# Splitting a stage's second unit of weights one stage earlier, sums of squares on TensorE, and the memory's norm found once

**Trace summary.** How to read it: one execution, slowest core, us unless ns; L and a number is a source line. 1 busy time by engine, 2 the same in 40 slices (tenths; PEclk the granted TensorE clock), 3 DMA queues, 4 the chain that set the end, 5 groups by cost and what they waited for, 6 DMA issues and landing times. The chain is left out here.

```text
span 4183.9 us, 46830 instructions
## 1 busy us (share of the span) xinstructions
PE 3945.1 (94%) x18372; PEld 3138.4 (75%) x18372; DVE 2293.3 (55%) x3157; ACT 1412.3 (34%) x1770; POOL 4.5 (0%) x13
## 2 busy tenths in 40 slices
PE   7999997989999999998798999979999999889998
PEld 5888853987888888774597888843677888777886
DVE  5334756555334444575665444577746764547763
ACT  3322421333322332341232332234243542334541
POOL 0000000000000000000000000000000000000000
PEclk9999998999999999999898999979999999899999
DMA  3222210002222322221001222300222222222222
GB/s 116 99 87 101 91 61 0 1 21 98 93 88 93 110 90 90 99 71 51 1 1 56 95 92 91 103 21 1 91 81 91 95 90 86 92 91 91 90 93 78
DMA packets 51510, 312.54 MB, mean 75 GB/s; under 512 B 6190, under 2 KB 6896, under 8 KB 23348
## 3 DMA queue, kind: packets, MB, share of 16 engines
q1 hardware_dynamic: 51380, 310.77, 21.7%
HBM read 308.65 MB, written 2.10 MB: 74 GB/s over the span
## 5 line engine op out<-in xcount | busy, mean ns | idle before, releaser
L145 PE MATMUL bank<-hidden_hi,w_hi 128*128 128x512 f32 x2688 | 1056.5, 393 | 50.5 <-DVE w_lo L179 30.2
L146 PE MATMUL bank<-hidden_lo,w_hi 128*128 128x512 f32 x2688 | 1052.1, 391 | 0.0
L147 PE MATMUL bank<-hidden_hi,w_lo 128*128 128x512 f32 x2688 | 1051.2, 391 | 0.0
L244 DVE TENSOR_TENSOR w_lo<-w_raw,w_hi 128x2048 fp32r<-128x2048 f32 (+1 forms) x290 | 600.4, 2071 | 449.1 <-ACT w_hi L239 379.4
L239 ACT ACTIVATE w_hi<-w_raw 128x2048 fp32r<-128x2048 f32 (+1 forms) x274 | 471.5, 1721 | 592.3 <-PE bank L147 546.7
L145 PEld LDWEIGHTS bank<-hidden_hi,w_hi 128*128 128x128 f32 x2688 | 508.3, 189 | 172.3 <-issue 29.2
L147 PEld LDWEIGHTS bank<-hidden_hi,w_lo 128*128 128x128 f32 x2688 | 508.3, 189 | 107.0
L146 PEld LDWEIGHTS bank<-hidden_lo,w_hi 128*128 128x128 f32 x2688 | 508.4, 189 | 104.8
L145 PE MATMUL bank<-ffn_act_hi,w_hi 128*128 128x512 f32 x704 | 273.9, 389 | 0.0
L146 PE MATMUL bank<-ffn_act_lo,w_hi 128*128 128x512 f32 x704 | 273.9, 389 | 0.0
L147 PE MATMUL bank<-ffn_act_hi,w_lo 128*128 128x512 f32 x704 | 273.9, 389 | 0.0
(11 more groups left out here) (414 smaller groups left out, 5543.3 us busy)
## 6 DMA issues: line engine op xcount, KB each, us to landing
w_raw<-in_w_gu SPq DMA_DIRECT2D x132, 1024.0 KB, 4.8
w_raw<-in_w_down SPq DMA_DIRECT2D x96, 704.0 KB, 4.0
w_raw<-in_w_in SPq DMA_DIRECT2D x28, 1024.0 KB, 4.8
w_raw<-in_w_xattn SPq DMA_DIRECT2D x24, 1024.0 KB, 4.8
w_raw<-in_w_out SPq DMA_DIRECT2D x8, 1024.0 KB, 4.8
w_raw<-in_w_xattn_o SPq DMA_DIRECT2D x8, 1024.0 KB, 4.8
hyena_dft<-in_c_dft SPq DMA_DIRECT2D x6, 1024.0 KB, 10.3
w_raw<-in_w_qkv SPq DMA_DIRECT2D x6, 1024.0 KB, 4.9
```

Of the source, the lines that this page charges most:

```text
L145: nc.tensor.matmul(out, w_hi, x_hi, start=start, stop=False)
L146: nc.tensor.matmul(out, w_hi, x_lo, start=False, stop=False)
L147: return nc.tensor.matmul(out, w_lo, x_hi, start=False, stop=stop)
L244: nc.vector.tensor_tensor(self.lo[:, slot, 0:width], self.raw[:, slot, 0:width], self.hi[:, slot, 0:width].bitcast(F32), ALU.subtract)\
```

**Timings so far.**

| what | value |
|---|---|
| time, median of 3 runs | 4185.41 us (4179.85 to 4186.41) |
| profiled execution: its time / its span | 4185.87 us / 4183.9 us |
| mean granted TensorE clock | 0.968 |
| TensorE busy | 3945.1 us, 94% |
| VectorE busy | 2293.3 us, 55% |
| ScalarE busy | 1412.3 us, 34% |
| split of slot 1 at a stage's start, ScalarE (L232) | 16 times, median 1917 ns |
| the mean of squares by TensorE (L264) | 24 records for 12 products, median 590 ns, two overlapping ones for each product |

**Reference program.**

```python
def rmsnorm(x, gain):
    y = x * rsqrt(mean(x * x, -1) + 1e-6)
    return y * gain

# first block, for i in 0, 1
x = x + 0.5 * swiglu(rmsnorm(x, ffn1_norm[i]), ...)     # 1024 -> 2816 -> 1024
x = x + concat(deltanet(...), hyena(...)) @ w_out[i]    # from rmsnorm(x, mix_norm[i]) @ w_in[i]
x = x + 0.5 * swiglu(rmsnorm(x, ffn2_norm[i]), ...)
x = rmsnorm(x, final_norm)
# second block, for i in 0, 1
x = x + (attention if i == 0 else pool_mixer)(rmsnorm(x, ...))
x = x + memory_cross_attention(rmsnorm(x, xattn_norm[i]), rmsnorm(mem, mem_norm[i]), ...)  # mem: 256 x 1024
x = x + conv_gated_ffn(rmsnorm(x, ffn_norm[i]), ...)
return rmsnorm(x, final_norm)
```

**Change tried.**

- `Early.split_act` and `split_dve` take a slot; `second_act` and `second_dve` split slot 1 at the end of the preceding stage, for next stages of the kinds "pairs" and "rows" (eleven stages). A stage whose early part has a kind no longer splits slot 1 at its start; the others (the out projections) do so still.
- Opening stage: the first unit of weights is loaded after two tiles of x and split after two tiles of `h`; ScalarE makes the squares of all eight tiles, and TensorE sums them by eight products with the mean matrix.
- Pool stage: TensorE sums the squares in the same way; VectorE's sums go, and the first split comes one tile earlier.
- Cross attention: the memory's inverse root is found in the first layer only (one Square on ScalarE, one reduction on VectorE) and kept in `mem_rinv`; the second layer reuses it.

```diff
-    def split_act(self, act, S, used=None):
+    def split_act(self, act, S, used=None, slot=0):
...
+    def second_act(self, act, S, used=None):
+        if self.kind in ("pairs", "rows"):
+            self.split_act(act, S, used, 1)
+
+    def second_dve(self, dve, S):
+        if self.kind in ("pairs", "rows"):
+            self.split_dve(dve, S, 1)
...
     def begin_act(self, act, nc, S):
         act.sem_inc(S.sem("w_hi0"), 1)
+        if self.early.kind is not None:
+            act.sem_inc(S.sem("w_hi1"), 1)
+            return
...
     def begin_dve(self, dve, nc, S):
         dve.sem_inc(S.sem("w_split0"), 1)
+        if self.early.kind is not None:
+            dve.sem_inc(S.sem("w_split1"), 1)
+        else:
+            self.split_dve(dve, nc, S, 1, 0)
...
# out_stage and ffn, at the end of ScalarE's and VectorE's part
+            then.second_act(act, S, (S.sem("w_used1"), turns))
+            then.second_dve(dve, S)
...
# cross attention, TensorE
-                pe.wait_ge(S.sem("mem_squares"), 1)
-                token_squares_pe(nc, m, mssq, 0).then_inc(mnorm.sem("mean_square"), 1)
+                if i == 0:
+                    pe.wait_ge(S.sem("mem_squares"), 1)
+                    token_squares_pe(nc, m, mssq, 0).then_inc(mnorm.sem("mean_square"), 1)
...
# cross attention, VectorE
-                for k in range(KD):
-                    if k == KD // 2:
-                        scaled_out(0, 0)
-                        ring.split_dve(dve, nc, S, 0, 1)
-                    steps.then_wait(nc.vector.tensor_tensor(msq[:, 0:MEM], mem[:, k, :], mem[:, k, :], ALU.mult))
-                    last = nc.vector.tensor_tensor(mssq[:, 0:MEM], mssq[:, 0:MEM], msq[:, 0:MEM], ALU.add)
-                    if k < KD - 1:
-                        steps.then_wait(last)
-                last.then_inc(S.sem("mem_squares"), 1)
+                if i == 0:
+                    steps.then_wait(nc.vector.memset(mssq[:, MEM:T], 0.0))
+                    dve.wait_ge(S.sem("mem_squared"), 1)
+                    nc.vector.tensor_reduce(mssq[:, 0:MEM], msq[:, :, :].rearrange("p k t -> p t k"), AXIS.X, ALU.add)\
+                        .then_inc(S.sem("mem_squares"), 1)
+                else:
+                    dve.wait_ge(S.sem("mem_loaded"), 16)
+                scaled_out(0, 0)
+                ring.split_dve(dve, nc, S, 0, 1)
+                if i == 0:
+                    dve.wait_ge(mnorm.sem("rms"), 1)
+                    refine_rsqrt(nc, steps, m.mem_rinv[:, 0:TT], m.rms[:, 0:TT], m.bank[7][:, 0:TT], m.rtmp[:, 0:TT])
...
# pool stage, TensorE
+            def mean_squares(tiles):
+                for d in tiles:
+                    pe.wait_ge(S.sem("squared"), d + 1)
+                    nc.tensor.matmul(m.bank[7][:, :], m.mean[:, :], m.normed[:, d % 2, :], start=(d == 0),
+                                     stop=(d == KD - 1)).then_inc(S.sem("summed"), 1)
...
+                if g:
+                    mean_squares((2 * g - 2, 2 * g - 1))
+            then.products(pe, S, lambda: mean_squares((KD - 2, KD - 1)))
...
# pool stage, VectorE
-                dve.wait_ge(S.sem("squared"), d + 1)
-                nc.vector.tensor_tensor(m.ssq[:, :], m.ssq[:, :], m.normed[:, d % 2, :], ALU.add)\
-                    .then_inc(S.sem("summed" if d < KD - 1 else "squares"), 1)
...
-                if d == KD - 3:
+                if d == KD // 2:
                     then.split_dve(dve, S)
+            then.second_dve(dve, S)
...
# opening stage, SyncE and VectorE
-            for k in range(0, KD, 2):
+            sp.dma_start(m.x[:, 0:2, :], io["x_t"][:, 0:2, :]).then_inc(S.sem("x_loaded0"), 16)
+            sp.dma_start(m.w_raw[:, 0, :], then.src[then.first]).then_inc(then.loaded[0], 16)
+            for k in range(2, KD, 2):
...
-                square_dve(nc, m, steps, k, S.sem("squares") if k == KD - 1 else None)
                 hidden_dve(dve, nc, m, S, k, gain)
-            then.split_dve(dve, S)
+                if k == 1:
+                    then.split_dve(dve, S)
+            then.second_dve(dve, S)
```

More of the change, by code:

```diff
@@ L169, in load, with split_dve, products @@
             sp.dma_start(self.m.w_raw[:, slot, :], self.src[self.first + slot]).then_inc(self.loaded[slot], 16)
-    def split_act(self, act, S, used=None):
+    def split_act(self, act, S, used=None, slot=0):
         if used is not None:
             act.wait_ge(*used)
[L174 to L182, removed]
+        act.wait_ge(self.loaded[slot], 16)
+        self.nc.scalar.activation(self.m.w_hi[:, slot, :], self.m.w_raw[:, slot, :], ACT.Copy)\
+            .then_inc(S.sem("next_hi"), 1)
+    def split_dve(self, dve, S, slot=0):
+        dve.wait_ge(S.sem("next_hi"), slot + 1)
+        self.nc.vector.tensor_tensor(self.m.w_lo[:, slot, :], self.m.w_raw[:, slot, :],
+                                     self.m.w_hi[:, slot, :].bitcast(F32), ALU.subtract)\
+            .then_inc(S.sem("next_split"), 1)
+    def second_act(self, act, S, used=None):
[4 more added lines that the diff above has]
+            self.split_dve(dve, S, 1)
+    def products(self, pe, S, mean=None):
         nc, m = self.nc, self.m
@@ L192, in products @@
                              start=(k == 0), stop=False)
-            pe.wait_ge(S.sem("squares"), 1)
-            mean_square(nc, m)
+            if mean is None:
+                pe.wait_ge(S.sem("squares"), 1)
+                mean_square(nc, m)
+            else:
+                mean()
         elif self.kind == "rows":
@@ L373, in _ @@
             steps = Steps(dve, S.sem("dve_steps"))
+            free_banks(dve, S)
             ring.begin_dve(dve, nc, S)
-            free_banks(dve, S)
-            ring.split_dve(dve, nc, S, 1, 0)
             if renorm is not None:
@@ L494, in _ @@
                         .then_inc(S.sem("inner_squared"), 1)
+            if then is not None:
+                then.second_act(act, S, (S.sem("w_used1"), turns + KD))
         @S.block.vector
@@ L944, in cross_attention @@
             mem_hi = place("mem_hi", [P, KD, MEM], F32R)
+            lo_at = place.at
             mem_lo = place("mem_lo", [P, KD, MEM], F32R)
-            msq = place("msq", [P, T])
             mssq = place("mssq", [P, T])
+            place.at = lo_at
+            msq = place("msq", [P, KD, MEM])
             mnorm = Renamed(S, "mem_")
@@ L1012, in _ @@
                 root_act(act, nc, m, S)
+                if i == 0:
+                    act.wait_ge(S.sem("mem_loaded"), 16)
+                    nc.scalar.activation(msq[:, :, :], mem[:, :, :], ACT.Square).then_inc(S.sem("mem_squared"), 1)
                 split_next(0, 0)
                 split_next(0, 1)
-                act.wait_ge(mnorm.sem("mean_square"), 1)
-                token_root_act(act, nc, m, mnorm)
+                if i == 0:
+                    act.wait_ge(mnorm.sem("mean_square"), 1)
+                    token_root_act(act, nc, m, mnorm)
                 split_next(1, 0)
@@ L1044, in scaled_out @@
                                                 m.rb[:, :], ALU.mult).then_inc(S.sem(f"moved{slot}"), 1)
-                steps.then_wait(nc.vector.memset(mssq[:, :], 0.0))
-                dve.wait_ge(S.sem("mem_loaded"), 16)
-                for k in range(KD):
-                    if k == KD // 2:
-                        scaled_out(0, 0)
-                        ring.split_dve(dve, nc, S, 0, 1)
-                    steps.then_wait(nc.vector.tensor_tensor(msq[:, 0:MEM], mem[:, k, :], mem[:, k, :], ALU.mult))
-                    last = nc.vector.tensor_tensor(mssq[:, 0:MEM], mssq[:, 0:MEM], msq[:, 0:MEM], ALU.add)
-                    if k < KD - 1:
-                        steps.then_wait(last)
-                last.then_inc(S.sem("mem_squares"), 1)
+                if i == 0:
+                    steps.then_wait(nc.vector.memset(mssq[:, MEM:T], 0.0))
+                    dve.wait_ge(S.sem("mem_squared"), 1)
+                    nc.vector.tensor_reduce(mssq[:, 0:MEM], msq[:, :, :].rearrange("p k t -> p t k"), AXIS.X, ALU.add)\
+                        .then_inc(S.sem("mem_squares"), 1)
+                else:
+                    dve.wait_ge(S.sem("mem_loaded"), 16)
+                scaled_out(0, 0)
+                ring.split_dve(dve, nc, S, 0, 1)
+                if i == 0:
+                    dve.wait_ge(mnorm.sem("rms"), 1)
+                    refine_rsqrt(nc, steps, m.mem_rinv[:, 0:TT], m.rms[:, 0:TT], m.bank[7][:, 0:TT], m.rtmp[:, 0:TT])
+                nc.vector.tensor_tensor(m.diag[:, :, :], for_heads(m.ident[:, :], TT), over_heads(m.mem_rinv[:, 0:TT], P),
+                                        ALU.mult).then_inc(mnorm.sem("rinv_diag"), 1)
                 scaled_out(0, 1)
                 ring.split_dve(dve, nc, S, 1, 1)
-                token_inverse_dve(dve, nc, m, mnorm, steps)
-                nc.vector.tensor_tensor(m.diag[:, :, :], for_heads(m.ident[:, :], TT), over_heads(m.rinv[:, 0:TT], P),
```

(40 more changed lines are left out.)

**Outcome.** Run time went down by 1.1%.

The changed kernel takes 4139.27 us (median of four runs, 4136.13 to 4144.77) against 4185.6 us before (median of four): 46.3 us less, a ratio of 0.9894 with a 95% interval of 0.9876 to 0.9911. The profiled execution took 4139.47 us, its span is 4137.7 us.

The account below looks back on a forecast made before the run. TensorE is busy 94% of the span, so only its waits can pay: 6.5 (opening) + 20 (memory's norm) + 4.5 (pool) + 8 (moved split) - 2 (stage ends) = 37 us, 4148 us; predicted 4149 us, range 4135 to 4166.

Parts of the forecast that it names:

- the moved split of the second unit: Starts of eleven stages: ScalarE and VectorE work leaves them, so 8 us of TensorE's waits on late splits are gained.
- the memory's norm: Two cross-attention stages: without the pause for sums of squares, each gains 5.6 plus about 4.5 us, 20 us together.
- the pool stage: Pool stage: no VectorE sum per tile and the split one tile earlier; the 4.0 us wait goes, 4.5 us gained.
- Opening: Opening stage: first product near 13.4 us instead of 26.23, eight mean-square products instead of one, stage end near 28.5; 6.5 us gained.
- One reading in that step: Memory's norm: 3631.67 to 3642.05, 10.4 us, read as 24 slow products, where the following 24 take 5.44 us.
- The cost at the stage ends: Ends of the stages preceding those eleven: the moved split should just fit beside TensorE's products; 2 us charged in all.
- The way to a slower kernel: Eleven stage ends each held 4.2 us, 46 us against 39 gained, about 4192 us; slower was given 0.02.
- A single wait of 6.8 us: TensorE's one 6.8 us wait on a late split, pooled with ten totalling 15.3 us; 8 us of all counted as gained.

**Why the prediction came out right, and which of its steps failed.**

The prediction said 4149 us, 37 us less; measured were 4139.27 us, 46.3 us less, within its range. Direction and mechanism were right: in a kernel whose TensorE is busy 94% of the time, what a change brings is the sum of TensorE's waits, and of the slow products behind them. That the total lies so near is partly luck: the moved split of the second unit was sized too small, the memory's norm and the pool stage too large, and 7.5 us came from stages that the sum left out.

The main cause of the gain is that TensorE no longer pauses for VectorE. The largest part lies in the projections of the two cross attentions, 99.53 and 99.09 us before, 89.89 and 89.09 us after. There TensorE waited 5.6 us for the memory's sums of squares and then ran at half the granted clock. With the pause filled by 24 products whose output nothing reads, and the sums as late as ever, these stages were 3.6 and 3.3 us shorter: that is what the clock alone cost. 5.6 us of waiting and 3.3 to 3.6 us of slow products make about 9 of the 9.6 and 10.0 us gained.

- Opening, predicted 6.5 us from an earlier first product and more mean products: the next stage starts 6.6 us earlier (29.09 instead of 35.66 us). Right, in both halves: 13.2 us by the earlier first product, about 6 us given back by seven more mean products.
- Memory's norm found once, predicted 20 us, as a wait of 5.6 us and about 4.5 us of slow products in each of two stages: 19.6 us in the projections, 3.5 us of it lost again in the rest of the cross attentions, so 16.1 us net. The size of the 19.6 us is in part luck. With this edit alone the projections gained 6.6 and 10.2 us, 16.7 us; in the first of them TensorE then waited 1.2 us for a late split of weights, with slow products behind it, and only the moved split took that wait away. The loss of 3.5 us is no effect of the new norm: with the norm alone changed, these rests kept their length within 0.03 us. It appears only in kernels with the moved split, and not evenly: with that alone the first rest got 2.0 us longer and the second 1.5 us shorter. It goes with the granted clock, a mean of 0.96 and 0.95 over the two rests where it was 0.98 and 0.96.
- One reading in that step was wrong. It took 10.4 us between two instructions of VectorE for the time of 24 slow products. Slow were the eight small products for the sums and 12 or 13 products behind them; the rest of the 24 ran at the full pace.
- It also counted this pause as the memory part's alone. With only the split moved, the wait for the sums fell from 5.6 to 2.3 us, since the sums are queued behind that split on VectorE; the two parts, measured apart, gave 10.1 us more in these stages than together.
- Pool stage, predicted 4.5 us for a wait of 4.0 us that goes: 2.5 us. The wait is gone, and so are slow products around it (granted clock 0.64 over the last products of the pool before, 0.75 over the 24 behind the wait, and 1.00 now). But the squares are now summed by eight products on TensorE, which this step put at nothing: they take 1.9 us for each two, where one product stood with 1.02 us, about 6 us more.

```profile
3593.60:3597.40 3.80, 3.71 (x20) 3.42 (x20) 2.10 (x3) 1.97 (x5) 0.00 (x0) 0.64 0.00 0
3601.20:3608.50 7.30, 7.22 (x24) 5.84 (x25) 4.15 (x7) 2.49 (x4) 0.00 (x0) 0.75 0.00 0
```

```profile
3567.40:3573.30 5.90, 5.90 (x26) 4.70 (x25) 2.56 (x5) 4.30 (x5) 0.00 (x0) 1.00 0.00 0
```

- Moved split of the second unit, predicted 8 us less 2 us at the stage ends. **This is the step that failed, by its size.** The waits on a late split fell from 15.3 to 3.9 us, 11.4 us, and in the two conv-gated feed-forward stages the wait of 4.1 us became one of 2.0 us, behind which the clock stayed up: products that had run 0.43 us apart now run 0.23 us apart, which gave 2.6 us more in the first of them (13 products) and about 1.7 us in the second (8 products). The six feed-forward stages alone gained 13.5 us, the cost at their ends included. Putting only this split back made the kernel 18.3 us slower, where the prediction had 6. The waits that went and the slow products behind them, less the 2 us, come to near 14 us.
- The share of the clock in this is not certain in every execution: in the kernel with only the split moved, the second conv-gated stage had the same wait of 2.0 us, but eight slow products behind it, and gained 2.3 instead of 3.8 us.
- The cost at the stage ends was sized well: the pauses of TensorE before the first product of the eleven stages add up to 7.5 instead of 5.4 us, 2.1 us more. The way to a slower kernel that the prediction named, each of eleven stage ends held by 4.2 us, did not occur.
- A single wait of 6.8 us for a split, in the attention's first projection, was counted among those that may shrink. It did not: it is 6.8 us in all eight traces. No run tried to shorten it. In the trace before, ScalarE starts to split two units in a row only at 2722.62 us, when TensorE has made its last product, and VectorE makes their rests only at 2726.91 us, behind its work on the heads:

```profile
2722.62 3.69 ACT L239 ACTIVATE w_hi<-w_raw 128x2048 fp32r<-128x2048 f32 x2
...
2726.91 4.49 DVE L244 TENSOR_TENSOR w_lo<-w_raw,w_hi 128x2048 fp32r<-128x2048 f32 x2
```

- The two mixers (delta net and hyena) gained 7.5 us that the sum did not have. Only the start of their first stage and the end of their last are changed. From a mixer's first product to the first one that reads `mixin_feats` it is 97.2 us in every trace in which the second unit is split at a stage's start, and 95.2 to 96.8 us in those with the moved split: so by that point 0.4 to 2.0 us of each mixer's gain are its effect. The rest shifts: the mixers gained 3.6 and 3.9 us in one trace and 1.9 and 7.1 us in another of the same kernel, and with only the pause for the memory's sums filled, which acts long after the first mixer, that mixer was 3.6 us shorter too. What sets where the stretches at a low clock fall in them stays open.

**What to carry to other kernels.**

Price a wait of TensorE as the wait and the slow products behind it: read the granted clock in a window right after it. Here 4.1 and 5.6 us of pause were followed by 8 to 13 products at half speed in each trace, 2.0 us by none in five cases and by eight in a sixth. So cutting a pause in half can be worth more than its half, but only the wait itself is sure. Where the pause can't be removed, products without use in it gave back 3.3 to 3.6 us each. And two changes that unload one queue ahead of one wait are not to be added up.

**What the runs showed of the hardware.**

- Products of 128 x 512 in fp32r start 0.43 us apart at the low clock and 0.227 us at the high one (24 in 5.44 us). The Trainium skill, "TensorE: Matmul & The Clock Gate", section "Wait — 56ns, not 53.3ns?", has 426.7 and 215.7 ns for 512 columns; the first agrees, the second is 5% under what this trace shows, and the measurement decides.
- A product with plain float32 operands (the mean of squares) leaves two records, 0.43 us apart at the full clock: 16 records took 7.03 us for eight products, almost four times an fp32r product each.
- A pause need not be long for the clock to fall, and its length alone does not decide. With the memory's norm alone changed the clock fell behind a pause of 1.2 us. With the split alone moved it fell behind one of 2.3 us, to a mean of 0.63 over the next 4.6 us (lines below), and behind one of 2.0 us in the second conv-gated stage. In both conv-gated stages of the changed kernel it held through 2.0 us.

```profile
3007.10:3009.39 2.29, 0.01 (x1) 0.00 (x0) 2.15 (x6) 1.91 (x1) 0.00 (x0) 1.00 0.79 304
3009.39:3014.00 4.61, 4.61 (x17) 3.94 (x18) 4.44 (x9) 0.26 (x1) 0.00 (x0) 0.63 0.28 84
```

- One kernel differs between executions by more than its quietest stages suggest: 15 runs of the kernel before lie between 4177.76 and 4186.8 us, and two traces of the changed kernel 5.2 us apart differ in the opening, the mixers, the attention and the first cross attention, which all have products at the slow pace in them, and agree within 0.03 us in the feed-forward stages, the pool stage and the second cross attention.
